# Weight slots stored as two blocks of 4 KB rows

## The diff under test

The host stores each slot as `[2, 128, 1024]` in place of `[128, 2048]`: first the left half of all 128 rows, then the right half. The load's two access patterns get a third dimension, so the ring buffer holds the same bytes as before. One DMA still moves one slot, as 256 runs of 4 KB instead of 128 runs of 8 KB; the two runs of one partition lie 512 KB apart in memory. Gathers and all other instructions are unchanged.

```diff
@@ build, block.sync @@
             def load(n):
                 if n >= RING:
                     sp.wait_ge(*freed(n))
-                sp.dma_start(ring[n % RING][:, :], weights[n]).then_inc(landed[n % RING], 16)
+                sp.dma_start(ring[n % RING][:, :].rearrange("p (h f) -> p h f", h=2), weights[n].rearrange("h p f -> p h f"))\
+                    .then_inc(landed[n % RING], 16)
@@ _slots (host) @@
     k, c = w.shape[0] // P, w.shape[1] // columns
     t = w.reshape(k // k_per_slot, k_per_slot, P, c, columns).transpose(3, 0, 2, 1, 4)
-    return t.reshape(-1, P, SLOT)
+    return t.reshape(-1, P, 2, SLOT // 2).transpose(0, 2, 1, 3)
```

## The program it belongs to

```python
def reference(x, positions, w_in, b_in, ...):
    cos, sin = _rope_tables(positions, x.dtype)
    for l in range(DEPTH):                       # DEPTH = 1, x is (1, 512, 2048)
        mix = _mixer(x, cos, sin, w_in[l], ...)  # z = x @ w_in + b_in ... return m @ w_mix_out
        x = _layer_norm(ALPHA * x + mix, ln1_g[l], ln1_b[l])
        ffn = _peer(x, w_peer_q[l], sub_keys_1[l], sub_keys_2[l], expert_u[l], expert_v[l])
        x = _layer_norm(ALPHA * x + ffn, ln2_g[l], ln2_b[l])
    return x

def _peer_chunk(xc, w_peer_q, sub_keys_1, sub_keys_2, expert_u, expert_v):
    q = (xc @ w_peer_q).reshape(C, PEER_HEADS, 2, HALF_KEY)
    ...                                          # top 16 of 16,384 experts for each of 8 heads
    h = jnp.einsum('cd,ced->ce', xc, expert_u[eidx])
    a = jax.nn.gelu(h, approximate=False) * g
    return jnp.einsum('ce,ced->cd', a, expert_v[eidx])
```

## Baseline

| | |
|---|---|
| time, median of 3 runs | 728.18 us (727.62 to 728.35) |
| span of the profiled execution, slowest core | 736.4 us (cores: 721.0 to 736.4) |
| TensorE matmul busy | 552.4 us (75%) |
| VectorE busy | 376.6 us (51%) |
| DMA | 35,221 packets, 238.78 MB, mean 324 GB/s |
| chain of waits, largest parts by line | weight loads 21%, TensorE L757 14%, VectorE L1337 13%, TensorE L418 12% |
| weight loads, issue to landing | 108 of 1024 KB, median 33.7 us |

### One profiled run, no edit

How to read it: one execution, slowest core, us unless ns; L and a number is a source line. 1 busy time by engine, 2 the same in 40 slices (tenths; PEclk the granted TensorE clock), 3 DMA queues, 4 the chain that set the end, 5 groups by cost and what they waited for, 6 DMA issues and landing times.

```text
span 736.4 us, 6515 instructions; the slowest of 8 cores (721.0 to 736.4 us)
## 1 busy us (share of the span) xinstructions
PE 552.4 (75%) x2508; PEld 232.1 (32%) x2508; DVE 376.6 (51%) x752; ACT 84.8 (12%) x267; POOL 205.6 (28%) x135
## 2 busy tenths in 40 slices
PE   3799999999977866587923036322497988999996
PEld 0122323344311212256613034121242544444331
DVE  0500497321100100229889999999989845681002
ACT  0000011642100010021010013200131012000000
POOL 0000000000000000004383547866688633243400
PEclk9799998888888899989865565555587588888887
DMA  8999999999999999999999999998999999988992
GB/s 241 335 345 341 340 341 336 346 343 336 341 339 344 343 335 341 341 340 343 335 336 342 339 340 319 337 346 295 332 312 331 343 342 329 314 279 274 307 345 102
DMA packets 35221, 238.78 MB, mean 324 GB/s; under 512 B 5510, under 2 KB 5766, under 8 KB 6314
## 3 DMA queue, kind: packets, MB, share of 16 engines
q0 software_dynamic: 18432, 122.27, 48.9%
q1 hardware_dynamic: 16758, 116.09, 46.5%
HBM read 249.78 MB, written 0.52 MB: 340 GB/s over the span
## 4 chain that ended last, share of the span: by engine, by line
PE 42%; DMA 27%; DVE 25%; issue 2%; POOL 1%; SPq 1%; ACT 0%; DVEq 0%
DMA ring<-weights 21%; PE sc L757 14%; DVE ring L1337 13%; PE z L418 12%; DMA ring<-exp_u,expert 4%; PE z L701 2%; DMA ring<-exp_v,expert_v 2%; PE z L468 2%; PE yps L713 2%; DVE hot_a L1216 2%; DVE claims L1222 2%; PE z L471 1%; PE tr L686 1%; POOL ring L384 1%; PE sc L672 1%
## 5 line engine op out<-in xcount | busy, mean ns | idle before, releaser
L384 POOL DMA_INDIRECT ring<-exp_u,expert x64 | 116.7, 1824 | 290.6 <-DVE expert L1205 211.2
L1337 DVE SCALAR_TENSOR_TENSOR ring<-ring,x 128x2048 f32<-128x2048 f32 x64 | 144.0, 2286 | 6.4 <-DMA ring<-exp_u,expert 6.2
L757 PE MATMUL sc<-ring,spread 128*64 128x512 f32 x512 | 142.5, 714 | 4.8 <-DMA ring<-exp_v,expert_v 4.8
L418 PE MATMUL z<-ring,xT 128*64 128x512 f32 x384 | 106.0, 696 | 6.8 <-DMA ring<-weights 6.8
L388 POOL DMA_INDIRECT ring<-exp_v,expert_v x64 | 87.4, 1365 | 82.3 <-PE sc L757 49.4
L757 PEld LDWEIGHTS sc<-ring,spread 128*64 128x64 f32 x512 | 39.9, 157 | 91.4 <-issue 82.5
L672 PE MATMUL sc<-claims,hot_a 128*128 128x128 f32 x128 | 22.6, 359 | 52.7 <-DVE claims L1222 52.7
L701 PE MATMUL z<-table,hot_at 128*128 128x256 f32 x128 | 45.1, 502 | 7.8 <-ACT z L908 7.8
L418 PEld LDWEIGHTS z<-ring,xT 128*64 128x64 f32 x384 | 29.4, 152 | 66.2 <-issue 49.1
L418 PE MATMUL z<-ring,mT 128*64 128x512 f32 x128 | 32.2, 624 | 16.3 <-DMA ring<-weights 15.5
L713 PE MATMUL yps<-posts,hot_a 128*128 128x64 f32 x128 | 23.2, 366 | 23.4 <-DVE posts L1309 23.4
(11 more groups left out here) (256 smaller groups left out, 562.3 us busy)
## 6 DMA issues: line engine op xcount, KB each, us to landing
ring<-weights SPq DMA_DIRECT2D x108, 1024.0 KB, 33.7
xT<-x_t SPq DMA_DIRECT2D x1, 1152.0 KB, 11.9
ring<-exp_u,expert POOLq DMA_INDIRECT x64, 17.8
ring<-exp_v,expert_v POOLq DMA_INDIRECT x64, 16.7
out<-y SPq DMA_DIRECT2D x2, 256.0 KB, 2.2
xT<-x_t SPq DMA_DIRECT2D x1, 384.0 KB, 3.6
par<-params SPq DMA_DIRECT2D x1, 272.0 KB, 14.1
con<-consts SPq DMA_DIRECT2D x1, 172.0 KB
```

Source lines behind the costliest of these rows:

```text
L384: pool.indirect_dma_start(ring[n % RING][:, :], None, exp_u, bass.IndirectOffsetOnAxis(ap=expert[:, unit, k:k + 1], axis=0)).then_inc(gath ...
L418: m = pe.matmul(z[T * e:T * e + T, bank, 0:width], stationary(kt), w[:, c:c + width], start=not begun and kt == 0, stop=kt == n_kt - 1)
L757: m = pe.matmul(sc[T * e:T * e + T, b, :], spread[:, unit, k, :], w[:, c:c + B], start=False, stop=last)
L1337: dve.scalar_tensor_tensor(out=row, in0=row, scalar=1.0, in1=x2[:].rearrange("p c f -> p (c f)"), op0=ALU.mult, op1=ALU.mult, accum_out=hi ...
```

## On the chip

New time over old: 1.0095, so slower.

With the loads cut into 4 KB runs the kernel takes 735.14 us (median of 10 runs, 734.13 to 736.73); the kernel before takes 728.43 us beside it. The ratio is 1.0095, 95% interval 1.0082 to 1.0109, so about 6.9 us slower (6.0 to 7.9). In some executions the cores of one die are disturbed and take longer; every ratio here is of undisturbed executions alone, and so is not quite the quotient of the medians.

What follows compares the result with a forecast made beforehand. The prediction took the DMA engines as the limit in the first 320 us of loads, then VectorE and finally TensorE; 728.2 us before plus 0.5 us of unhidden packet cost gave 728.7 us, range 724.5 to 740 us.

Steps and rivals of the forecast that it cites:

- likeliest case: Whole kernel: 728.7 us after 728.2 us before; chance 0.50 of staying within 0.2%.
- the sum: Weight loads: half a packet's time for half its bytes, about 193 ns for 4 KB, plus 0.5 us not hidden: 728.7 us.
- The loads are bound by the DMA engines in the first 320 us: Weight loads, all DMA traffic there: DMA engines are the limit, share 0.99 to 1.00 at 340 to 343 GB/s.
- The cost between packets is mostly hidden, 0.5 us left: Loads' queue, 13,824 added packets: memory behind the engines seems to set the rate, so only 0.5 us isn't hidden.
- the rival: Loads' queue: 17 ns exposed for each added packet, 15 us, ending at 743 us; slower by over 0.2% had chance 0.33.
- Issuing stays ahead: Load issue: loads take a median of 33.7 us from issue to landing, some ten deep, so longer issue has room.
- A better read from two streams: Weight loads: two streams 512 KB apart might read better, for 2 or 3 us; faster by over 0.2% had chance 0.17.

## Review

### Why the prediction was right about the range and wrong about the likeliest case

**The main cause.** The kernel is 0.95% slower, 735.14 against 728.43 us, because each of the 13,824 added packets costs its DMA engine about 10.3 ns and nothing hides it: in the mean over the packet records, 8 KB take 394.2 ns as two packets where they took 383.9 ns as one. Over 16 engines that is 13,824 x 10.3 ns / 16 = 8.9 us more for the loads. With 4 KB runs that lie next to each other the kernel took 737.18 us, ratio 1.0081, at the same 331 GB/s. With 8 KB runs 864 KB apart it took 729.89 us, ratio 0.9997. With 2 KB runs, three times the added packets, it took 759.90 us, ratio 1.0407. It is the number of packets and not their place, at the distances tried. Nor is it the shorter queue or TensorE's clock: with 8 KB runs and at most seven loads under way, at a granted clock of 1.00 from 95 to 195 us where the profile of before has 0.83, the kernel took 730.40 us, ratio 0.9996. The kernel before took 730.36 us beside these four.

**Range and likeliest case.** 735.14 us lies in the range of 724.5 to 740 us, but the likeliest case was 728.7 us, and slower had a chance of 0.33 against 0.50 for no change. The range held because it left room for the packet price that the sum had put at almost nothing, and not because the sum was right.

**The loads are bound by the DMA engines in the first 320 us: right.** The DMA share stayed at 0.99 to 1.00 from 40 to 350 us, and the rate fell from between 340 and 343 GB/s to between 331 and 333.

**The cost between packets is mostly hidden, 0.5 us left: this is the step that failed.** At 10.3 ns for each added packet 8.9 us of load time were added, and the kernel became 6.9 us longer. The reason given was that loads and gathers both run at 21.2 GB/s an engine, though the gathers' rows are scattered, so that the memory had to set the rate. But both move packets of 8 KB. Equal rates say that place doesn't matter, which the 8 KB runs 864 KB apart bore out, and nothing about the size of a packet. The packets are held up: an 8 KB packet takes 383.9 ns in the mean, 75 ns beyond its median of 309 ns. What holds them up is not shown. But that hold-up goes with the bytes (38 ns for 4 KB, 20 ns for 2 KB), and the fixed price is added to it, not hidden under it. The Trainium skill, DMA: Bandwidth & Descriptors, "Where 436 GB/s comes from", says that the memory's side binds loads from HBM. Had that side alone bound here, the fixed price would have been hidden; the trace doesn't agree, as the rate from 95 to 195 us followed the packets' size: 341, 331 and 314 GB/s for 8, 4 and 2 KB.

**The price of a packet, as the rival put it.** The strongest way to slower was 17 ns exposed for each packet, 15 us in all. Its mechanism is the one found, and its size was too large. No working was given for the 17 ns; the only evidence beside it was the first 20 us, with small packets, 241 GB/s and a DMA share of 0.86. Most of that low rate is not the price: the 8 KB packets of the stretch themselves took 468 ns in the mean on core 4, against 382 ns from 40 to 195 us. The price was in the trace of before in a better place: packets of 4 bytes take 9 ns, of 3,072 bytes 121 ns, of 8 KB 309 ns, one line with 9 ns at no bytes. Times 13,824 / 16 that gives 7.8 us. The Trainium skill, DMA: Bandwidth & Descriptors, "Measured", has about 10.5 ns for each of the 64 packets of a 4 KB DMA issued from GpSimd, with the pair's other core idle. The 10.3 ns here are close to it, but are what a packet adds to a load of 1 MB with all cores loading, so the trace doesn't test that figure. The same page of the Trainium skill, "Why small descriptors are slow (HBM only)", speaks of a fixed overhead of about 3 cycles for a packet, at the 850 MHz of its "Where 436 GB/s comes from" an estimate of 3.5 ns; the trace doesn't agree, as the measured price is three times as high.

**Issuing stays ahead: right.** One issue took SyncE a median of 2.9 us where it took 2.6 us, a load still landed a median of 23.1 us after its issue (before 33.7 us), and the DMA engines did not run idle. With 8 KB runs and at most seven loads under way, 21.8 us from issue to landing, the kernel took 730.40 us, ratio 0.9996, so a queue that short costs nothing by itself.

**What of the loss reaches the end.** The end depends on the load that finishes the mixer, the 92nd of 108. The landing of the last mixer load, in us, on cores 0 to 3 and as a mean over all eight cores, from the chain of waits (start and length of the last wait for a load added):

| kernel | core 0 | 1 | 2 | 3 | mean of 0 to 3 | mean of all 8 |
|---|---|---|---|---|---|---|
| before | 301.2 | 299.0 | 300.7 | 298.7 | 299.9 | 300.6 |
| the change | 305.4 | 306.0 | 306.3 | 308.9 | 306.7 | 306.4 |
| 4 KB runs next to each other | 306.7 | 307.9 | 308.1 | 307.3 | 307.5 | 307.6 |
| 8 KB runs far apart | 299.4 | 302.7 | 298.0 | 301.0 | 300.3 | 300.3 |
| 8 KB runs, at most seven loads | 299.6 | 300.0 | 301.0 | 301.0 | 300.4 | 300.9 |
| 2 KB runs | 323.5 | 321.7 | 320.0 | 322.8 | 322.0 | 322.3 |

Each row is one execution, and its cores differ by up to 6 us. The load lands 5.8 to 6.8 us later with the change, 7.0 to 7.6 us with 4 KB runs next to each other, and 21.7 to 22.1 us with 2 KB runs. From the price, 92/108 of 8.9 us is 7.6 us and 92/108 of 26.7 us is 22.7 us. The last 16 loads, which the expert queries need, come later too, and TensorE waits 8.3 us for them, but for the change no long wait for a load stands in core 3's chain after 318 us. From the landing to the first long wait for a gather it is 47.8 us on core 3 before and 47.7 us after, so the delay of about 6 to 7 us at the mixer's end is the 6.9 us of the time. With 2 KB runs 22 of the 29.7 us are there at the mixer's end; the rest arises behind it and was not isolated. Its chain has the last loads landing at 412 us, beside the first gathers.

**A better read from two streams: not seen.** A 4 KB packet takes 197.1 ns in the mean with the halves 512 KB apart and 197.3 ns with them next to each other.

### What to carry to other kernels

Where the DMA share is 1.00, count the packets: here each cost about 10 ns of a DMA engine on top of its bytes, although the engines were also held up by something else, so 256 packets in place of 128 for 1 MB cost 2.7% of the rate. Keep a run as long as the row in SBUF allows. Where in memory it lies didn't matter at the distances tried: 4 KB runs next to each other took as long as those 512 KB apart, and 8 KB runs 864 KB apart cost nothing that the time shows. Other distances were not tried. To cost such a change, fit a line through packet times of different sizes in the trace at hand, and don't take equal rates of two queues with equal packets as a sign that packets are free.

### What the runs showed of the hardware that was not expected

- Hold-up of packets under full load and the fixed price add: the mean for 8 KB of data is 383.9, 394.2 and 414.8 ns as one, two and four packets, and each added packet is worth 10.3 ns in both steps.
- The DMA share on the page does not tell this loss: from 95 to 195 us it was 1.00 at 341 GB/s and 1.00 at 331 GB/s. The price is inside the busy time.
- More packets to a load make the queue hold fewer loads, but not in proportion: the median from issue to landing on core 3 was 33.2, 23.1 and 17.7 us at 128, 256 and 512 packets a load. With 8 KB runs and a limit of seven loads, 21.8 us, it cost nothing by itself; a shorter queue was not tried alone.
